# Hybrid DeltaNet encoder on eight cores: inverses stored in one transfer, decay lanes stored by SyncE, unit lanes loaded sooner, gate sums copied ahead of the first inverse steps

## The diff under test

The four stores of a tile's inverses (one for each group of 32 lanes) become one transfer over all 128 lanes; the same for the sample tile. The stores of `at` move from ScalarE's list to SyncE's, right ahead of the loads of the lanes. The unit rows of `lane_n` are loaded ahead of the wait for these stores. In the periods of the main part, VectorE copies the gate sums of the next tile ahead of the first inverse steps instead of after the state's scaling.

```diff
--- before.py
+++ after.py
@@ -505,13 +505,12 @@
         def store_last_inverses():
 
             sp.wait_ge(s["lane_steps"], lane_steps(SAMPLE))
-            columns = io["nn_lanes"][1].rearrange("(c q) l r -> q l c r", q=SHARES)
-            for q in range(SHARES):
-                sp.dma_start(columns[q][0:HEADS], lane_n[q * LANES:q * LANES + HEADS, 1, :, :]).then_inc(s["last_nn_out"], 16)
+            columns = io["nn_lanes"][1].rearrange("(c q) l r -> (q l) c r", q=SHARES)
+            sp.dma_start(columns, lane_n[:, 1, :, :]).then_inc(s["last_nn_out"], 16)
 
         def load_last_inverses():
 
-            sp.wait_ge(s["last_nn_out"], LANE_LOADS)
+            sp.wait_ge(s["last_nn_out"], 16)
             sp.wait_ge(s["y_full"], FIRST + 1)
             sp.dma_start(nn[1][0:SMALL, :, 0:SMALL], io["nn_lanes"][1, :, 0:HEADS, :]).then_inc(s["last_nn_in"], 16)
 
@@ -609,13 +608,22 @@
                 sp.wait_ge(s["v_turned"], t)
             sp.dma_start(vc[:, :, :], io["proj"][V_UNIT:V_UNIT + 4, :, t * P:t * P + P].rearrange("u p c -> p u c")).then_inc(s["vc_in"], 16)
 
+        def to_lanes(f):
+
+            sp.wait_ge(s["at_done"], by(f, 2))
+            if f >= 2:
+                sp.wait_ge(s[f"lanes_in{f % 2}"], by(f // 2 - 1, LANES_IN))
+            for b in range(BLOCKS32):
+                here = slice(b * SMALL, b * SMALL + SMALL)
+                sp.dma_start(io["at_lanes"][f % 2, b * HEADS:b * HEADS + HEADS, :, :].rearrange("h j i -> j h i"),
+                              at[f % AT_RING][here, :, here]).then_inc(s["at_out"], 16)
+
         def load_lanes(t):
 
+            if t >= 2:
+                sp.wait_ge(s["nn_out"], by(t - 2, 16))
+            sp.dma_start(lane_n[:, t % 2, :, :], io["lane_one"]).then_inc(s[f"lanes_in{t % 2}"], 16)
             sp.wait_ge(s["at_out"], by(t, 16 * BLOCKS32))
-            if t >= 2:
-                sp.wait_ge(s["nn_out"], by(t - 2, LANE_LOADS))
-
-            sp.dma_start(lane_n[:, t % 2, :, :], io["lane_one"]).then_inc(s[f"lanes_in{t % 2}"], 16)
             for q in range(SHARES):
                 sp.dma_start(lane_a[q * LANES:q * LANES + LANES, t % 2, :, :], io["at_lanes"][t % 2]).then_inc(s[f"lanes_in{t % 2}"], 16)
 
@@ -624,13 +632,12 @@
             sp.wait_ge(s["lane_steps"], lane_steps(t))
             if t >= 2:
                 sp.wait_ge(s["nn_in"], by(t - 2, LANE_LOADS))
-            columns = io["nn_lanes"][t % 2].rearrange("(c q) l r -> q l c r", q=SHARES)
-            for q in range(SHARES):
-                sp.dma_start(columns[q], lane_n[q * LANES:q * LANES + LANES, t % 2, :, :]).then_inc(s["nn_out"], 16)
+            columns = io["nn_lanes"][t % 2].rearrange("(c q) l r -> (q l) c r", q=SHARES)
+            sp.dma_start(columns, lane_n[:, t % 2, :, :]).then_inc(s["nn_out"], 16)
 
         def load_inverses(t):
 
-            sp.wait_ge(s["nn_out"], by(t, LANE_LOADS))
+            sp.wait_ge(s["nn_out"], by(t, 16))
             if t >= 2:
                 sp.wait_ge(s["y_full"], t - 1)
             else:
@@ -674,6 +681,7 @@
                 store_rows(p - 1)
             if f is not None:
                 load_values(f)
+                to_lanes(f)
                 load_lanes(f)
             if ahead is not None:
                 load_keys(ahead)
@@ -1265,14 +1273,14 @@
                 copy_gates(ahead)
             if t is not None:
                 update(t)
+            if ahead is not None:
+                copy_sums(ahead)
             if f:
                 first_inverse_steps(f)
             if t is not None:
                 scale_state(t)
             if p % 3 == 1:
                 gate_sums(p // 3)
-            if ahead is not None:
-                copy_sums(ahead)
             if t is not None:
                 new_state(t)
             if q is not None:
@@ -1540,16 +1548,6 @@
             act.activation(k_inverse[:, :], norm_log[:, :], ACT.Exp, scale=-1.0).then_inc(s["k_norms"], 1)
             act.activation(k_length[:, f % 2, :], norm_log[:, :], ACT.Exp, scale=0.5).then_inc(s["k_norms"], 1)
 
-        def to_lanes(f):
-
-            act.wait_ge(s["at_done"], by(f, 2))
-            if f >= 2:
-                act.wait_ge(s[f"lanes_in{f % 2}"], by(f // 2 - 1, LANES_IN))
-            for b in range(BLOCKS32):
-                here = slice(b * SMALL, b * SMALL + SMALL)
-                act.dma_start(io["at_lanes"][f % 2, b * HEADS:b * HEADS + HEADS, :, :].rearrange("h j i -> j h i"),
-                              at[f % AT_RING][here, :, here]).then_inc(s["at_out"], 16)
-
         def slot(p, j):
             if p < 0 or p >= PERIODS or j >= len(products(p)):
                 return
@@ -1576,8 +1574,6 @@
             if p - 1 in ROWS:
                 silus(p - 1)
                 act.preload_act_table_set("natural_log_exp_and_others")
-            if f is not None:
-                to_lanes(f)
             if p:
                 slot(p, 0)
             if t is not None:
```

## What the kernel has to compute

```python
decay = jnp.exp(jnp.where(causal, G[..., :, None] - G[..., None, :], -jnp.inf))
kk = jnp.einsum('bhnid,bhnjd->bhnij', k, k)
A = jnp.where(strict, beta[..., :, None] * kk * decay, 0.0)
T = A + jnp.eye(chunk, dtype=A.dtype)
W = lax.linalg.triangular_solve(T, (beta * jnp.exp(G))[..., None] * k, left_side=True, lower=True, unit_diagonal=True)
U = lax.linalg.triangular_solve(T, beta[..., None] * v, left_side=True, lower=True, unit_diagonal=True)
...
def step(S, xs):
    W_c, U_c, qk_c, qd_c, kd_c, gt_c = xs
    u = U_c - jnp.einsum('bhck,bhkv->bhcv', W_c, S)
    o = jnp.einsum('bhck,bhkv->bhcv', qd_c, S) + jnp.einsum('bhij,bhjv->bhiv', qk_c, u)
    S = gt_c[..., None, None] * S + jnp.einsum('bhck,bhcv->bhkv', kd_c, u)
    return S, o
```

## The kernel as it stood

| | |
|---|---|
| time, median of 3 runs | 914.3 us (912.59 to 916.01) |
| profiled execution | 916.14 us, span of its slowest core 914.1 us |
| spans of the eight cores | 894.7 to 914.1 us |
| PE busy | 788.8 us (86%) |
| DVE busy | 603.0 us (66%) |
| ACT busy | 465.4 us (51%) |
| POOL busy | 387.8 us (42%) |

### Profiler output for the unedited kernel

How to read it: one execution, slowest core, us unless ns; L and a number is a source line. 1 busy time by engine, 2 the same in 40 slices (tenths; PEclk the granted TensorE clock), 3 DMA queues, 4 the chain that set the end, 5 groups by cost and what they waited for, 6 DMA issues and landing times. The chain is left out here.

```text
span 914.1 us, 19411 instructions; the slowest of 8 cores (894.7 to 914.1 us)
## 1 busy us (share of the span) xinstructions
PE 788.8 (86%) x7102; PEld 706.2 (77%) x7102; DVE 603.0 (66%) x1332; ACT 465.4 (51%) x1301; POOL 387.8 (42%) x970
## 2 busy tenths in 40 slices
PE   0487888999999999998899999579995999999994
PEld 0477777778888888887778888558763899999994
DVE  5686677768878877876767756355544566654555
ACT  2575854765566667656556452064331555543331
POOL 0540246776777877777767866571000000000000
PEclk9997999999999999999999999766997899999997
DMA  6525545543543433346535355660011855555521
GB/s 172 199 66 117 117 97 124 123 84 88 119 118 85 114 89 100 86 103 147 148 87 172 107 162 140 215 185 13 1 35 52 298 184 182 181 186 175 182 93 47
DMA packets 129832, 114.19 MB, mean 125 GB/s; under 512 B 69293, under 2 KB 111957, under 8 KB 129738
## 3 DMA queue, kind: packets, MB, share of 16 engines
q1 hardware_dynamic: 110154, 110.60, 42.3%
q10 hardware_dynamic: 19584, 2.36, 1.8%
HBM read 93.28 MB, written 21.48 MB: 126 GB/s over the span
## 5 line engine op out<-in xcount | busy, mean ns | idle before, releaser
L1677 POOL TENSOR_TENSOR a_lane_t<-a_lane_a,a_lane_n 128x60 f32<-128x60 f32 (+21 forms) x474 | 167.6, 354 | 134.0 <-DVE a_lane_n L1205 61.9
L175 PE MATMUL a_product<-a_h_hi,a_w_hi 128*128 128x384 f32 (+4 forms) x544 | 195.1, 359 | 4.6 <-ACT a_row L1432 2.8
L1679 POOL TENSOR_TENSOR a_lane_n<-a_lane_n,a_lane_t 128x60 f32<-128x60 f32 (+21 forms) x474 | 172.1, 363 | 37.2
L176 PE MATMUL a_product<-a_h_lo,a_w_hi 128*128 128x384 f32 (+4 forms) x544 | 177.8, 327 | 0.0
L177 PE MATMUL a_product<-a_h_hi,a_w_lo 128*128 128x384 f32 (+4 forms) x544 | 177.7, 327 | 0.0
L2589 DVE TENSOR_TENSOR c_w_lo<-c_raw,c_w_hi 128x1024 fp32r<-128x1024 f32 x64 | 78.5, 1226 | 63.4 <-ACT c_w_hi L2534 63.4
L175 PEld LDWEIGHTS a_product<-a_h_hi,a_w_hi 128*128 128x128 f32 x544 | 107.2, 197 | 14.4 <-ACT a_row L1432 3.5
L176 PEld LDWEIGHTS a_product<-a_h_lo,a_w_hi 128*128 128x128 f32 x544 | 107.5, 198 | 0.0
L177 PEld LDWEIGHTS a_product<-a_h_hi,a_w_lo 128*128 128x128 f32 x544 | 107.1, 197 | 0.0
L1070 DVE SCALAR_TENSOR_TENSOR a_row<-a_pre,a_taps,a_row 128x384 f32<-128x384 f32 (+2 forms) x156 | 94.2, 606 | 5.2 <-ACT a_row L1432 0.9
L2534 ACT ACTIVATE c_w_hi<-c_raw 128x1024 fp32r<-128x1024 f32 x64 | 67.5, 1054 | 44.1 <-PE c_product L177 39.5
(11 more groups left out here) (281 smaller groups left out, 1688.1 us busy)
## 6 DMA issues: line engine op xcount, KB each, us to landing
c_raw<-in_w_ff SPq DMA_DIRECT2D x64, 512.0 KB, 3.6
a_lane_a<-scratch_at_lanes SPq DMA_DIRECT2D x72, 128.0 KB, 3.3
a_x<-in_x SPq DMA_DIRECT2D x16, 512.0 KB, 4.9
a_own_landed<-in_w_own SPq DMA_DIRECT2D x10, 512.0 KB, 6.1
a_raw<-in_w_kv SPq DMA_DIRECT2D x9, 512.0 KB, 8.1
k_kc<-scratch_proj SPq DMA_DIRECT2D x18, 256.0 KB, 4.0
a_vc<-scratch_proj SPq DMA_DIRECT2D x18, 256.0 KB, 3.9
scratch_proj<-a_row SPq DMA_DIRECT2D x8, 576.0 KB, 4.1
```

The lines of the kernel that those rows point to most:

```text
L175: pe.matmul(out, w_hi, x_hi, start=first, stop=False)
L176: pe.matmul(out, w_hi, x_lo, start=False, stop=False)
L1677: pool.tensor_tensor(term, left, right, ALU.mult).then_inc(s["lane_steps"], 1)
L1679: pool.tensor_tensor(here, here, term, ALU.add).then_inc(s["lane_steps"], 1)
```

## A guess before measuring

The prediction took a two-tile loop through GpSimd, SyncE and VectorE to bound the first two thirds. Its sum, -1.4 - 0.9 - 0.3 + 2.2 = -0.4 us a pass, times nine about -3.5 us, gave 911 us, 8 in 10 between 899 and 921.

## Measured

The edit cost 0.72% of the run time.

The changed kernel takes 921.59 us (median of 7 runs, 918.27 to 924.96), against 914.3 us before (median of 7). The ratio is 1.0072 with a 95% interval of 1.0045 to 1.0098: slower by about 6.6 us, where 911 us had been forecast.

A forecast was written before the change was run, and what follows sets the result against it.

The forecast's parts named there:

- a loop over two tiles: First two thirds: GpSimd's inverses, SyncE's store and load, VectorE's update and first steps bound the kernel; about nine passes.
- The cost of the sums: Gate sums copied ahead of VectorE's first inverse steps start these 2.7 us later, counted as 2.2 us a pass on average.
- the gains: Three savings on each pass of the loop: 1.4 us from the store, 0.9 from ScalarE, 0.3 from the lanes.
- One store instead of four: SyncE's store of the inverses takes a quarter of 1.83 us to issue, bringing the load forward about 1.4 us a pass.
- ScalarE relieved of issuing: Without decay stores, ScalarE makes the copy that VectorE's L1175 awaits sooner: about 1 us a pass, 0.9 counted.
- Lanes sooner: Lanes arriving earlier on each pass of the loop save perhaps 0.3 us a pass.
- a hold of SyncE by the row store: SyncE is sometimes held by a row store ahead of the decay stores; no size given.
- Its way to the other side: Sums cost 2.7 us every pass, SyncE stores inverses 0.5 late: loop gains 0.6, about 920 us; slower by over 0.5%: 0.28.

## Review

### Why the prediction was wrong

**The main cause.** The change as a whole is 0.72% slower because the gate sums were put ahead of the first inverse steps. That part alone makes the kernel before 1.22% slower (928.0 us against 917.76 us beside it); taken back out of the changed kernel, the time is that of before again (ratio 0.9992). With the sums alone in front, the first steps begin 2.86 us after the start of the update instead of 1.10 (means over the cores), GpSimd begins its 27 steps that much later, and the inverses are back that much later for VectorE, two periods on. The traces show it in the length of a pass, from one update to the update two tiles on (means over the cores, tiles 3 to 14): 52.90 us before, 54.75 with the sums in front, 54.01 in the changed kernel, where the first steps are 1.62 us later and the way from store to load is 0.51 us shorter. With GpSimd's last four steps left out as well, the kernel with the sums in front takes 915.87 us, the time of before (ratio 0.9997), although VectorE still idles 18.1 us at the sums: the cost runs through the loop that GpSimd's chain is part of. What the shorter chain would bring with the sums in their old place was not run.

**The loop was read rightly.** The prediction took a loop over two tiles, from GpSimd to the store and load, to VectorE and back to GpSimd, as what bounds the first two thirds. Moving VectorE's first steps behind the scaling of the state, the sums and the new state (1.25% slower) and shortening GpSimd's chain both bear that out.

**The cost of the sums was seen, and sized too high.** The prediction took 2.2 us on each of nine passes, about 20 us. Measured were 1.76 us later first steps (2.86 less 1.10) and 11 us in all. The later four periods keep the old order, so the moved code stands ahead of the first steps of only 14 tiles, seven passes: seven times 1.76 is 12.3 us, near the 11. In some periods the first steps had been waiting for their lanes anyway (1.46 us ahead of those at 423.91 us in the kernel before), which hides part of the delay. The reading of the timeline was also too long: it let the copies of the sums run to 402.2 us, 1.7 us after TensorE's product, but there they had stood behind the first steps and the scaling. In the changed kernel the first steps begin 1.17 us after the product (at 400.82 us; the product took 0.44 us from 399.21).

**The step that failed: the gains.** They were put at 2.6 us a pass, 23 us in all. With the sums taken back and all else of the change kept, the three together bring 0.7 us, and 3.3 at most (ratio 0.9992, 0.9964 to 1.002).

- *One store instead of four*, forecast at 1.4 us a pass, brought 3.7 us in all (ratio 0.996 alone, 0.9925 to 0.9995). The issue did shrink from 1.93 to 0.39 us, more than forecast, but from the end of the issue to the issue of the load it then took 2.67 us instead of 1.64 (means over the cores): four short transfers had begun to move data while the later ones were still being issued. In the kernel before, the issue of the stores at 398.88 us ends at 400.71, and by the trace's packet records the first of their 1024 packets of 128 bytes starts at 400.08. Only 0.51 us a pass came through.
- *ScalarE relieved of issuing*, forecast at 0.9 us a pass out of VectorE's 18.7 us of waits for the carry-over. They became 17.0 us, and from VectorE's taking up of the inverses to the update it takes 18.9 us before and 19.0 after (means over the cores, tiles 3 to 14). Part of ScalarE's freed time went into other waits ahead of the copy that VectorE waits for:

```profile
ACT a_u L1502 <- PE a_one L859: 23.8, 12, 7.4
...
ACT a_row L1440 <- DMA scratch_proj<-a_row: 10.2, 8, 2.3
```

  (ScalarE's waits in the changed kernel, 120 to 570 us.) It waits for the row buffer to be stored, and for TensorE's product that it is to copy. An idle row that names "issue" told what ScalarE did, not that the copy could be done so much sooner. In one of the longest of VectorE's waits, near 419 us, it stands 2.65 us before and 2.63 us after. With the decay stores moved to SyncE and the unit lanes loaded ahead, and nothing else, the ratio is 1.0007 (0.9975 to 1.0038), although the idle time that ScalarE spent issuing ahead of L1427 (15.2 us in 8 waits before, 120 to 570 us) is gone. The Trainium skill, "DMA: Bandwidth & Descriptors", section "Issuing engines are not separate DMA queues", says that issuing from several engines saves only the time of the sequencer that issues. This case agrees: ScalarE's time was saved, and nothing more came of it (ratio 1.0007).
- *Lanes sooner*, forecast at 0.3 us a pass: they came later. With the sums put back VectorE waits 14.3 us for the decay lanes, 6.2 before (150 to 620 us). SyncE takes its list in order, and in every third period the row store and the load that waits for it stand ahead of the decay stores:

```profile
334.67 0.38 SPq L579 DMA_DIRECT2D scratch_proj<-a_row  x1
337.68 0.38 SPq L609 DMA_DIRECT2D a_vc<-scratch_proj  x1
338.15 1.93 SPq L618 DMA_DIRECT2D scratch_at_lanes<-a_at  x4
340.13 0.46 SPq L625 DMA_DIRECT2D a_lane_n<-in_lane_one  x1
341.35 1.71 SPq L628 DMA_DIRECT2D a_lane_a<-scratch_at_lanes  x4
```

  (SyncE's queue in the changed kernel with the sums put back.) It waits from 335.05 to 337.68 us for the rows to land, and the lanes' loads go out at 341.35, 6.7 us after the row store. In the kernel before, where ScalarE issued the decay stores, it is 4.6 us in the same period:

```profile
335.95 0.38 SPq L580 DMA_DIRECT2D scratch_proj<-a_row  x1
...
340.55 1.80 SPq L620 DMA_DIRECT2D a_lane_a<-scratch_at_lanes  x4
```

  The prediction named a hold of SyncE by the row store, but its sum has no term for it.

The parts taken one by one come to 1.0122 x 0.996 x 1.0007 = 1.0089, against 1.0072 (1.0045 to 1.0098) for all together: no further cause is needed. The prediction's sum was a small difference of large terms, both of them too large, and the gains by far more, so it came out on the wrong side. Its way to the other side, with the sums at 2.7 us and inverses stored 0.5 us late on every pass, gave about 920 us. That this is near the 921.59 us measured is luck: it kept the gains of 23 us and set against them a cost of 29 us, where 11 were measured.

### What to carry to other kernels

In a loop over several engines, an instruction of one engine that another stands waiting for goes first; work that is itself still waiting (here for TensorE's gate sums) goes behind it, even if that leaves the total work the same: here the order alone was worth 1.2%. Time saved in issuing is only a gain where the data then land sooner, or where what stood behind the issue was ready: look at what the engine would wait for next before counting it. And a wait that vanishes from the list may only be hidden by a longer one ahead of it, as the wait for the late decay lanes was by the wait for the sums.

### What had not been expected of the hardware

GpSimd's steps are mostly 0.3 us long but not always. In the timeline of the kernel before, VectorE and GpSimd:

```profile
364.85 1.36 POOL L1677 TENSOR_TENSOR a_lane_t<-a_lane_a,a_lane_n 128x49 f32<-128x49 f32 x1
364.86 1.22 DVE L1037 TENSOR_TENSOR a_x<-a_x,a_gain 128x1024 f32<-128x1024 f32 x1
366.11 1.28 DVE L1043 SCALAR_TENSOR_TENSOR a_x<-a_shift,a_real,a_x 128x1024 f32<-128x1024 f32 x1
366.29 1.24 POOL L1679 TENSOR_TENSOR a_lane_n<-a_lane_n,a_lane_t 128x49 f32<-128x49 f32 x1
...
367.61 0.27 POOL L1677 TENSOR_TENSOR a_lane_t<-a_lane_a,a_lane_n 128x42 f32<-128x42 f32 x1
```

While VectorE runs two operations of 1.2 to 1.3 us with two inputs in SBUF each, two GpSimd steps that take 0.28 us each two tiles later (at 417.89 and 418.24 us, while VectorE stands) last 1.36 and 1.24 us. The Trainium skill, "SBUF — State Buffer", section "Who interferes with whom", says that a VectorE instruction with two SBUF inputs contends with a GpSimd instruction that reads SBUF; the trace agrees. No run here took these operations away, so what they cost the loop was not tried.
